# Layer 0's input projections with weights in two parts, in a kernel of two decoder blocks on one core

## The chip, the cores and the metric

The kernel runs on one core of one Trainium2 chip. The metric is the device time of one execution in microseconds. A core has five engines with a queue of their own each: TensorE (PE in the profile; PEld is its weight load), VectorE (DVE), ScalarE (ACT), GpSimd (POOL) and SyncE (SP), which here only issues transfers. They wait for each other by semaphores.

## The reference, cut to what matters

A sequence of 256 tokens with 1024 features goes through a first block of two layers and a second block of one layer, everything in float32. The change touches layer 0 of the first block:

```python
h = rms_norm(x, norm_g)
a_u, a_v, a_g, b_q, b_k, b_v, b_g, m_q, m_g = split_cols(h @ w_in, EVEN_SPLITS)   # 1024 -> 4096
q = rms_norm(b_q.reshape(Bz, S, 8, 2, 32), b_qnorm)    # the same for k, then partial rope on both
o_b = rms_norm(diff_attention(q, k, v, lam), b_subln) * (1.0 - lam_init)
y_b = o_b.reshape(Bz, S, 512) * jax.nn.silu(b_g)
y_m = memory_attention(m_q, mem_n, m_wkv, m_qnorm, m_knorm) * jax.nn.silu(m_g)
y_a = chunked_sgu(gelu(a_u), gelu(a_v), a_ws, a_bs, a_vnorm) * jax.nn.silu(a_g)
return x + jnp.concatenate([y_a, y_b, y_m], axis=-1) @ w_out
```

Layer 1 has the same skeleton with a convolution and a sparse attention. The second block has a wide input projection (1024 to 7168), retention and a linear recurrence, two output projections, and a feed-forward part of 1024 to 6144 and 3072 to 1024.

## The kernel before

Activations lie as 256 tokens in two row tiles of 128 partitions (`rows`, `h_rows`, `x`) or, turned on TensorE, as eight feature tiles of 128x256 (the sources of a projection: `h_whole`, `y_whole`, `mem_t`, `h_t`, `y_t`). A weight matrix is cut into halves of 1024x256 (8 KB per partition); a half comes from memory as two quarters of 512 KB.

There are two kinds of halves. A **whole** half stays float32 in one buffer and is multiplied in one product, which the profile records as two matmuls (L489). A **split** half is held in two parts of a shorter type, an upper part `w_hi` and a low part `w_lo`, as its source is, and each product is three matmuls (L490 to L492): upper by upper, and each low part by the other's upper part. To make a split half, SP loads a quarter into `raw` (four slots), ScalarE rounds it into `w_hi` (L1005), GpSimd subtracts, `w_lo = raw - w_hi`, in four operations of 256 columns (L1993); only the very last half's low part is VectorE's (L1963). `split_to(n)` on ScalarE and GpSimd (L995, L1982) makes all split halves up to number n, so a call is a place in the engine's order. Split halves have three slots of two buffers; the next quarter is loaded when the low part of the quarter four before is done (L979).

In the first block all halves are whole (`WHOLE`, L85), in a ring of five slots (`w_whole`); SP loads half j when half j-5 has been multiplied (L961 to L966). `HALVES` (L87), the split ones, are the second block's. `h_whole`, `y_whole`, `mem_t` and the five slots lie in the same memory that later holds `h_t`, the six buffers of the split slots and part of what follows; so the second block's first split halves wait until the last whole halves in their place have been multiplied (`slot_left`, L424).

Layer 0 on TensorE (L634 to L690): turn the normed memory and project it (kv0), turn the normed x into `h_whole`, then b_q, b_k, m_qg0 and b_v, each two halves, with small turns between them. Before b_k TensorE waits for the normed memory keys (mk0), before m_qg0 for the normed and rotated q, before b_v for k. Those norms are VectorE's (`grouped_norm`, L1404, and `rope`): squares, sums, a mean (L1395); GpSimd takes the reciprocal root (L2001); then VectorE scales (L1412, L1415) and rotates (L1426 to L1431). GpSimd's whole order is a list of twenty roots (`NORMS`); before a root it makes the split halves up to the level that VectorE had reached in program order when it marked the mean (`norm_level`).

Then come twenty units of attention (`layer_units`). TensorE multiplies scores for two units ahead, VectorE takes row minima (L1545, L1549), ScalarE the exponentials (L1084), TensorE turns them (L622), ScalarE copies them (L1097), TensorE multiplies by the values (L629). Between these steps TensorE does a slice of the fill: the eight halves of a_v, a_u, a_g and b_g in 64 steps, evenly over the twenty units. The norm of a_v falls among the first units. After the units follow the layer's output projection (out0), layer 1, and the norm x2, with which the second block begins.

Of the kernel before, what the change touches and what calls it, by code (L numbers as in the profile page):

```python
# [27 lines left out]
WHOLE_SLOTS = 2 * SPLIT_SLOTS - 1  # L28
# [45 lines left out]

BESIDE_NORM = {"dq": 3, "dk": 2, "mq1": 3, "kc": 4}
# [4 lines left out]
def out_halves(layer):  # L80
# [4 lines left out]
WHOLE = (both_of(["kv0", "b_q", "b_k", "m_qg0", "b_v"] + L0_FILL) + out_halves(0)  # L85
         + both_of(["kv1"]) + CONV_IN + both_of(["d_q", "dkv1", "m_qg1", "cmp_w1", "dkv2", "c_g", "d_g"]) + out_halves(1))
HALVES = (both_of(["x_lru0", "x_lru1", "r_q", "r_k", "y_lru0", "y_lru1", "r_v0", "r_v1", "g_ret0", "g_ret1"]  # L87
# [3 lines left out]
          + both_of([f"down{FFN_STEPS - 1}"]))  # L91

# [6 lines left out]
               ("up_g0", 1): (8, 9)}  # L99

# [130 lines left out]
def build(nc, early_d, late_d, positions_d, x_d, mem_d, blocks_d, out_d):  # L231
# [6 lines left out]
    with ExitStack() as ctx:  # L238
# [13 lines left out]
        with ExitStack() as first_layers:  # L252
            h_whole, y_whole = ([first_layers.enter_context(nc.sbuf_tensor(n, [P, KT, S], F32))]
                                for n in ("h_whole", "y_whole"))
            mem_t = [first_layers.enter_context(nc.sbuf_tensor("mem_t", [P, KT, S], F32))]
            w_whole = first_layers.enter_context(nc.sbuf_tensor("w_whole", [P, WHOLE_SLOTS, HALF], F32))
# [84 lines left out]
        whole_landed = [sem(f"whole_landed{i}") for i in range(WHOLE_SLOTS)]  # L341
        w_hi_ready = sem("w_hi_ready")
        w_lo_ready = sem("w_lo_ready")
        w_lo_last = sem("w_lo_last")
        SRC = ([f"x2_{j}" for j in range(4)] + [f"ret_y{j}" for j in range(4)]
# [51 lines left out]

        def wait_half(eng, half):
            if half in whole_index:
                turn, i = divmod(whole_index[half], WHOLE_SLOTS)  # L400
                eng.wait_ge(whole_landed[i], 32 * (turn + 1))
            elif half in late_index:
                turn, i = divmod(late_index[half], LATE_WHOLE_SLOTS)
                eng.wait_ge(late_landed[i], 32 * (turn + 1))
            elif half == HALVES[-1]:
                eng.wait_ge(w_lo_last, 2)
            else:
                eng.wait_ge(w_lo_ready, 2 * (half_index[half] + 1))

        def split_part(w, q):  # L410

            return w[q // 2 % SPLIT_SLOTS][:, q % 2 * QUARTER:(q % 2 + 1) * QUARTER]

        def half_view(half, cols=HC):
            if half in whole_index:
                parts = [w_whole[:, whole_index[half] % WHOLE_SLOTS, :]]
            elif half in late_index:
                parts = [w_late[:, late_index[half] % LATE_WHOLE_SLOTS, :]]
            else:
                parts = [w[half_index[half] % SPLIT_SLOTS][:, :] for w in (w_hi, w_lo)]  # L420
            return [w.rearrange("p (k n) -> p k n", n=cols) for w in parts]


        def slot_left(eng, part):  # L424
            if part > 0:
                last = max(j for j in whole_done if j % WHOLE_SLOTS == part - 1)
                eng.wait_ge(*whole_done[last])
            else:
                eng.wait_ge(*whole_done[whole_index[("kv1", 1)]])
# [22 lines left out]
        def _(pe):  # L452
# [22 lines left out]
            def level():  # L475

                return begun[0] if begun[0] else -LEAD
# [169 lines left out]
            project("b_k", h_whole)  # L647
# [3 lines left out]
            project("m_qg0", h_whole)  # L651
# [3 lines left out]
            project("b_v", h_whole)  # L655
# [34 lines left out]
            layer_units(0, UNITS0, 0, operands0, (s for name, half in FILL[0] for s in rows_piece(name, half, h_whole)))  # L690
# [262 lines left out]
        def _(sp):  # L953
# [7 lines left out]
            for j in range(len(WHOLE)):  # L961
                if j >= WHOLE_SLOTS:
                    sp.wait_ge(*whole_done[j - WHOLE_SLOTS])
                for n in range(2):
                    sp.dma_start(w_whole[:, j % WHOLE_SLOTS, n * QUARTER:(n + 1) * QUARTER],
                                 blocks_d[2 * j + n]).then_inc(whole_landed[j % WHOLE_SLOTS], 16)  # L966

            def load_late(j):
                if j >= LATE_WHOLE_SLOTS:
                    sp.wait_ge(*late_done[j - LATE_WHOLE_SLOTS])  # L970
                for n in range(2):
# [19 lines left out]
        def _(act):  # L991
# [3 lines left out]
            def split_to(n):  # L995

                while split[0] < min(n, len(HALVES)):
                    j = split[0]
                    if j >= SPLIT_SLOTS:
                        act.wait_ge(*half_done[j - SPLIT_SLOTS])  # L1000
                    else:
                        slot_left(act, 2 * j)
# [185 lines left out]
            def gate_conv(i):  # L1188
                if i == CONV_END + 8:
# [11 lines left out]
            split_to(LEAD)  # L1201
# [121 lines left out]
        def _(vec):  # L1323
# [135 lines left out]
            odd_sources("x0_", h_whole[0], E("l0_norm"))  # L1459
# [315 lines left out]
            split_to(LEAD)  # L1775
            norm_rows("x2", x, h_rows)
            sources_lo("x2_", h_t, L("norm1"))
# [182 lines left out]

            for q in (2 * len(HALVES) - 2, 2 * len(HALVES) - 1):
                vec.wait_ge(w_hi_ready, q + 1)
                V.tensor_tensor(split_part(w_lo, q), raw[:, q % RAW_SLOTS, :], split_part(w_hi, q).bitcast(F32),  # L1963
                                ALU.subtract).then_inc(w_lo_last, 1)
# [13 lines left out]
        def _(pool):  # L1978
# [3 lines left out]
            def split_to(n):  # L1982

                while split[0] < min(n, len(HALVES) - 1):
                    j = split[0]
                    for q in (2 * j, 2 * j + 1):
                        pool.wait_ge(w_hi_ready, q + 1)
                        if j < SPLIT_SLOTS:
                            slot_left(pool, 2 * j + 1)
# [5 lines left out]
                    split[0] += 1  # L1995
# [132 lines left out]
```

## Time and profile before

| what | value |
|---|---|
| runs (us) | 1005.62, 1009.14, 1001.96; median 1005.62 |
| the profiled execution: time / span | 1001.88 / 1000.1 us |
| mean granted TensorE clock | 0.979 of full speed |
| PE / PEld busy | 927.4 (93%) / 837.5 (84%) |
| DVE / ACT / POOL busy | 440.8 (44%) / 331.1 (33%) / 439.6 (44%) |
| POOL in 40 slices, tenths | 0040000100011000004699678894260598999992 |

Busy shares are of the whole span. The span is 1.8 us shorter than the execution's own time; what lies around it is not profiled. The slices are 25 us each: GpSimd is almost idle in the first block (slices 1 to 18) and near full in the last quarter, where the chain that ended last runs along its low parts (22% of the span).

### The profile page before, as it was taken

The numbers are of one execution on the slowest core, as the hardware profiler recorded it, in microseconds if no ns is written. First come the engines' busy times: TensorE is split into PE (matmuls) and PEld (weight loads), VectorE is DVE, ScalarE is ACT, GpSimd is POOL, SyncE is SP. The second block draws the span as 40 slices with busy tenths as digits, with TensorE's granted clock in tenths as the row PEclk, the third lists the DMA queues.
The fourth block names the chain that finished last, engine by engine and source line by source line (L and its number), as shares of the span: only waits on it lengthen the run. The fifth ranks groups of instructions, "written<-read, shape, count | busy, mean of one in ns | idle before, by whom it ended". The sixth has DMA issues, their size and how long they took to land.

```text
span 1000.1 us, 14943 instructions
## 1 busy us (share of the span) xinstructions
PE 927.4 (93%) x5860; PEld 837.5 (84%) x5860; DVE 440.8 (44%) x943; ACT 331.1 (33%) x612; POOL 439.6 (44%) x561
## 2 busy tenths in 40 slices
PE   4999999999999998999998998899999998999995
PEld 4888778788888877877898997898988998899894
DVE  1443465522588788621894327501121444232133
ACT  3201343202001154521444665343110442443441
POOL 0040000100011000004699678894260598999992
PEclk9999989999999898999999999899999999999999
DMA  8453222234334411142444345252614255555551
GB/s 339 150 167 127 85 85 85 85 126 168 126 131 159 175 43 43 44 183 70 184 160 149 114 161 190 99 186 80 252 46 165 85 176 164 188 184 182 183 185 46
DMA packets 37637, 139.33 MB, mean 139 GB/s; under 512 B 4288, under 2 KB 4288, under 8 KB 37312
## 3 DMA queue, kind: packets, MB, share of 16 engines
q1 hardware_dynamic: 37424, 136.97, 39.9%
q10 hardware_dynamic: 144, 1.41, 0.3%
q8 instruction: 46, 0.75, 0.3%
q14 instruction: 23, 0.19, 0.1%
HBM read 137.32 MB, written 1.05 MB: 138 GB/s over the span
## 4 chain that ended last, share of the span: by engine, by line
PE 23%; POOL 23%; issue 2%; DVE 2%; ACT 1%; DMA 1%; DVEq 0%; ACTq 0%; POOLq 0%
POOL w_lo L1993 22%; PE psum L489 7%; PE psum L490 5%; PE psum L491 5%; PE psum L492 5%; DVE y_lo L1383 1%; DMA raw<-in_blocks 1%; POOL rstd L2001 0%; PE psum L553 0%; ACT w_hi L1005 0%; DVE h_rows L1974 0%; ACT act_tmp L1066 0%; ACT rows L1258 0%; DVE h_lo L1357 0%; PE psum L544 0%
## 5 line engine op out<-in xcount | busy, mean ns | idle before, releaser
L1993 POOL TENSOR_TENSOR w_lo<-raw,w_hi 128x256 fp32r<-128x256 f32 x536 | 404.2, 794 | 155.3 <-PE psum L489 79.6
L489 PE MATMUL psum<-w_whole,h_whole 128*128 128x256 f32 (+1 forms) x960 | 223.3, 387 | 1.9 <-ACT h_whole L1043 1.1
L490 PE MATMUL psum<-h_hi,w_hi 128*128 128x256 f32 x704 | 202.4, 287 | 11.1 <-POOL w_lo L1993 10.3
L2001 POOL TENSOR_TENSOR rstd<-mean_sq,minus_half 128x2 f32<-128x2 f32 (+4 forms) x20 | 35.0, 1752 | 400.3 <-DVE mean_sq L1395 400.3
L489 PEld LDWEIGHTS psum<-w_whole,h_whole 128*128 128x128 f32 x960 | 180.2, 195 | 27.1 <-issue 2.8
L491 PE MATMUL psum<-h_lo,w_hi 128*128 128x256 f32 x704 | 201.1, 286 | 0.0
L492 PE MATMUL psum<-h_hi,w_lo 128*128 128x256 f32 x704 | 201.0, 285 | 0.0
L1005 ACT ACTIVATE w_hi<-raw 128x1024 fp32r<-128x1024 f32 x136 | 139.5, 1055 | 123.2 <-DMA raw<-in_blocks 83.0
L490 PEld LDWEIGHTS psum<-h_hi,w_hi 128*128 128x128 f32 x704 | 137.0, 195 | 13.5 <-issue 13.5
L491 PEld LDWEIGHTS psum<-h_lo,w_hi 128*128 128x128 f32 x704 | 137.0, 195 | 0.1
L492 PEld LDWEIGHTS psum<-h_hi,w_lo 128*128 128x128 f32 x704 | 136.9, 194 | 0.0
L1084 ACT ACTIVATE logits<-psum,neg_max 128x128 f32<-128x128 f32 (+2 forms) x96 | 38.0, 400 | 64.7 <-DVE neg_max L1549 48.4
L489 PE MATMUL psum<-w_whole,y_whole 128*128 128x256 f32 x256 | 56.1, 380 | 1.9 <-DVE y_whole L1366 1.9
L490 PE MATMUL psum<-w_hi,h_hi 128*128 128x256 f32 x192 | 55.4, 288 | 1.2 <-POOL w_lo L1993 1.2
L489 PEld LDWEIGHTS psum<-w_whole,y_whole 128*128 128x128 f32 x256 | 48.6, 190 | 8.7 <-ACT y_whole L1040 2.3
L491 PE MATMUL psum<-w_lo,h_hi 128*128 128x256 f32 x192 | 54.4, 283 | 0.0
L492 PE MATMUL psum<-w_hi,h_lo 128*128 128x256 f32 x192 | 54.4, 283 | 0.0
L1499 DVE SCALAR_TENSOR_TENSOR h_rows<-rows,early,h_rows 128x256 f32<-128x256 f32 x120 | 52.9, 482 | 2.1
L1935 DVE TENSOR_SCALAR rows<-psum,attention 128x256 f32<-128x256 f32 x24 | 11.9, 539 | 82.0 <-PE psum L492 82.0
L1076 ACT ACTIVATE rows<-psum 128x512 f32<-128x512 f32 (+1 forms) x20 | 11.6, 578 | 100.6 <-PE psum L489 93.5
L490 PE MATMUL psum<-w_hi,y_hi 128*128 128x512 f32 x96 | 37.9, 395 | 2.4 <-POOL w_lo L1993 2.0
L490 PEld LDWEIGHTS psum<-w_hi,h_hi 128*128 128x128 f32 x192 | 36.8, 192 | 1.6 <-issue 1.5
(270 smaller groups left out, 1257.3 us busy)
## 6 DMA issues: line engine op xcount, KB each, us to landing
raw<-in_blocks SPq DMA_DIRECT2D x136, 512.0 KB, 3.5
w_whole<-in_blocks SPq DMA_DIRECT2D x96, 512.0 KB, 4.4
w_late<-in_blocks SPq DMA_DIRECT2D x20, 512.0 KB, 4.4
early<-in_early SPq DMA_DIRECT2D x1, 1647.0 KB, 7.3
attention<-in_late ACTq DMA_DIRECT2D x1, 1380.0 KB, 7.8
rows<-in_mem SPq DMA_DIRECT2D x2, 512.0 KB, 3.5
x<-in_x SPq DMA_DIRECT2D x1, 1024.0 KB, 9.4
out_x<-h_rows SPq DMA_DIRECT2D x2, 512.0 KB, 2.6
```

The costliest lines, as they stand in the source:

```text
L489: return nc.tensor.matmul(out, lhs[0], rhs[0], start=start, stop=stop, skip_group_check=shared_bank)
L490: nc.tensor.matmul(out, lhs[0], rhs[0], start=start, stop=False, skip_group_check=shared_bank)
L491: nc.tensor.matmul(out, lhs[0], rhs[1], start=False, stop=False, skip_group_check=shared_bank)
L492: return nc.tensor.matmul(out, lhs[1], rhs[0], start=False, stop=stop, skip_group_check=shared_bank)
L1005: nc.scalar.activation(split_part(w_hi, q), raw[:, q % RAW_SLOTS, :], ACT.Copy).then_inc(w_hi_ready, 1)
L1076: proj.freed(nc.scalar.activation(dst[:, :, c], bank_of((name, half)).rearrange("p (t n) -> p t n", t=T)[:, :, 0:cols[half]], ACT.Copy), ( ...
L1084: ins = nc.scalar.activation(logits[:, i % 3, u.seg(t)], psum[:, SCORE_BANK + score.slot(i), u.seg(t)], ACT.Exp, bias=neg_max[:, i % 4, t: ...
L1383: src_lo.mark(V.tensor_tensor(pair[1][at], src, pair[0][at].bitcast(F32), ALU.subtract), name, vec)
L1499: ins = V.scalar_tensor_tensor(dst, src, w, dst, ALU.mult, ALU.add)
L1935: ins = V.tensor_scalar(dst, src, w, L("ffn_conv_b")[:, f:f + 1], ALU.mult, ALU.add)
L1993: ins = nc.gpsimd.tensor_tensor(lo[:, at], full[:, at], hi[:, at].bitcast(F32), ALU.subtract)
L2001: rstd_ready.mark(nc.gpsimd.tensor_tensor(rstd[:, n % 2, 0:width], mean_sq[:, n % 2, 0:width], minus_half[:, 0:width], ALU.pow), name, pool)
```

## The change

Layer 0's sixteen input halves (b_q, b_k, m_qg0, b_v and the eight of the fill) become split halves. Their source is `h_t` in two parts: ScalarE makes all four upper parts and VectorE all four low parts, where each engine made two of the four whole ones. The low parts of three of the sixteen are VectorE's: that of b_k's second half ahead of mk0's turn-in, those of m_qg0's and b_v's second halves between the marks of q's and k's mean and the wait for the root. The other thirteen are GpSimd's, in `split_to` ahead of its roots. The memory of the first block is one tensor of ten blocks; whole halves use a ring of five of them (9, 4, 5, 6, 7), kv0 uses blocks 9 and 0, and split slot 0 (blocks 2 and 3) stays free of whole halves. SP's order becomes: kv0, the 32 quarters of layer 0, the whole halves up to layer 1's, four more quarters, then the halves of layer 1's output projection. The second block's first split half is made among layer 1's units, and only it, no longer the second, is ahead of x2's root on GpSimd.

```diff
+LOW_BESIDE_NORM = {"q": ("m_qg0", 1), "k": ("b_v", 1)}
-WHOLE = (both_of(["kv0", "b_q", "b_k", "m_qg0", "b_v"] + L0_FILL) + out_halves(0)
+L0_SPLIT = both_of(["b_q", "b_k", "m_qg0", "b_v"] + L0_FILL)
+WHOLE = (both_of(["kv0"]) + out_halves(0)
...
-HALVES = (both_of(["x_lru0", ...
+HALVES = (L0_SPLIT + both_of(["x_lru0", ...
+WHOLE_RING = [9, 4, 5, 6, 7]
+WHOLE_BLOCK = [9, 0] + [WHOLE_RING[j % len(WHOLE_RING)] for j in range(len(WHOLE) - 2)]
+def split_slot(j):
+    return (j + 2) % SPLIT_SLOTS
+VECTOR_LO = [("b_k", 1), ("m_qg0", 1), ("b_v", 1), HALVES[-1]]
...
             def level():
-                return begun[0] if begun[0] else -LEAD
+                if begun[0] <= len(L0_SPLIT):
+                    return min(begun[0], len(L0_SPLIT) - LEAD) if begun[0] else -LEAD
+                return begun[0]
...
-            project("b_q", h_whole)
+            project("b_q", h_t)
...
 # SyncE
+            def load_whole(j):
+                ahead, block = whole_ahead(j), WHOLE_BLOCK[j]
+                if ahead is not None:
+                    sp.wait_ge(*whole_done[ahead])
+                elif 2 <= block < MEM_BLOCK:
+                    last = max(i for i in range(len(L0_SPLIT)) if split_slot(i) == (block - 2) // 2)
+                    sp.wait_ge(*half_done[last])
...
                 if q >= RAW_SLOTS:
-                    sp.wait_ge(w_lo_ready, q - RAW_SLOTS + 1)
+                    sp.wait_ge(*low_parts(q - RAW_SLOTS))
...
+                if q == 2 * len(L0_SPLIT) - 1:
+                    for j in range(2, whole_index[("out1_r", 0)]):
+                        load_whole(j)
+                if q == 2 * len(L0_SPLIT) + RAW_SLOTS - 1:
+                    for j in range(whole_index[("out1_r", 0)], len(WHOLE)):
+                        load_whole(j)
...
 # ScalarE
+            split_to(2)
             copy_chunk("kv0", mkv[:, 0])
-            even_sources("x0_", h_whole[0], E("l0_norm"))
+            sources_hi("x0_", h_t, E("l0_norm"))
+            split_to(SPLIT_SLOTS)
...
             def gate_conv(i):
+                if i == 20:
+                    split_to(len(L0_SPLIT) + 1)
...
 # VectorE
+            def own_low_parts(half):
+                for q in (2 * half_index[half], 2 * half_index[half] + 1):
+                    vec.wait_ge(w_hi_ready, q + 1)
+                    V.tensor_tensor(split_part(w_lo, q), raw[:, q % RAW_SLOTS, :], split_part(w_hi, q).bitcast(F32),
+                                    ALU.subtract).then_inc(w_lo_vector, 1)
...
                 if name in BESIDE_NORM:
                     taps(BESIDE_NORM[name])
+                if name in LOW_BESIDE_NORM:
+                    own_low_parts(LOW_BESIDE_NORM[name])
...
-            odd_sources("x0_", h_whole[0], E("l0_norm"))
+            split_to(SPLIT_SLOTS)
+            sources_lo("x0_", h_t, E("l0_norm"))
...
+            own_low_parts(("b_k", 1))
             turn_in("mk0", mk_t[:, 0])
...
-            split_to(LEAD)
+            split_to(len(L0_SPLIT) + 1)
             norm_rows("x2", x, h_rows)
+            split_to(len(L0_SPLIT) + LEAD)
             sources_lo("x2_", h_t, L("norm1"))
...
 # GpSimd
-                while split[0] < min(n, len(HALVES) - 1):
+                while split[0] < min(n, len(HALVES)):
                     j = split[0]
+                    split[0] += 1
+                    if HALVES[j] in VECTOR_LO:
+                        continue
```

## Rows read from the trace of the kernel before

**Rows 1.** Busy time by stretch, units and a piece: us, engines' busy (x), PEclk, DMA.

```profile
127.00:187.00 60.00, 59.64 (x348) 51.11 (x348) 30.72 (x94) 25.31 (x82) 0.00 (x0) 0.96 0.26 89
...
127.40:131.00 3.60, 3.60 (x13) 3.26 (x14) 2.57 (x9) 2.74 (x10) 0.00 (x0) 0.50 0.00 0
```

**Rows 2.** TensorE in order of time: start, us, what xcount [idle before <-releaser].

```profile
34.75 14.05 PE L489 MATMUL psum<-w_whole,h_whole 128*128 128x256 f32 x64 [1.09 <-ACT h_whole L1043]
48.64 0.60 PE L553 MATMUL psum<-early,attention 128*128 128x128 f32 x4
...
62.89 1.04 PE L553 MATMUL psum<-early,rows 128*128 128x128 f32 x8
...
77.61 1.09 PE L553 MATMUL psum<-early,rows 128*128 128x128 f32 x8
...
92.35 0.60 PE L553 MATMUL psum<-early,rows 128*128 128x128 f32 x4
...
127.36 0.90 PE L622 MATMUL psum<-early,logits 128*128 128x128 f32 x3 [4.05 <-ACT logits L1084]
```

**Rows 3.** GpSimd in order of time: roots (L2001) and low parts (L1993).

```profile
52.91 5.43 POOL L2001 TENSOR_TENSOR rstd<-mean_sq,minus_half 128x32 f32<-128x32 f32 x1 [8.37 <-DVE mean_sq L1395]
...
197.36 2.90 POOL L2001 TENSOR_TENSOR rstd<-mean_sq,minus_half 128x16 f32<-128x16 f32 x1 [74.78 <-DVE mean_sq L1395]
...
294.93 3.13 POOL L2001 TENSOR_TENSOR rstd<-mean_sq,minus_half 128x16 f32<-128x16 f32 x1 [42.44 <-DVE mean_sq L1395]
...
467.65 5.52 POOL L1993 TENSOR_TENSOR w_lo<-raw,w_hi 128x256 fp32r<-128x256 f32 x8 [8.28 <-PE psum L489]
```

**Rows 4.** VectorE in order of time: layer 0's norms, and x2's mean.

```profile
36.97 0.23 DVE L1472 TENSOR_SCALAR cos<-cos 128x128 f32<-128x128 f32 x1
...
42.59 0.17 DVE L1395 TENSOR_SCALAR mean_sq<-sumsq 128x8 f32<-128x8 f32 x1
...
49.35 0.69 DVE L1441 COPY attention<-psum 128x512 f32<-128x512 f32 x1 [2.65 <-PE psum L553]
...
52.59 0.18 DVE L1395 TENSOR_SCALAR mean_sq<-sumsq 128x32 f32<-128x32 f32 x1
58.44 1.22 DVE L1412 TENSOR_TENSOR rows<-rows,rstd 128x1024 f32<-128x1024 f32 x1 [5.67 <-POOL rstd L2001]
...
79.82 0.69 DVE L1408 TENSOR_TENSOR scratch<-rows 128x512 f32<-128x512 f32 x1
...
470.93 0.22 DVE L1395 TENSOR_SCALAR mean_sq<-x_sums 128x2 f32<-128x2 f32 x1 [2.50 <-ACT act_tmp L1066]
```

**Rows 5.** TensorE in order of time, block 2: 49 split matmuls, first and last.

```profile
541.20 0.28 PE L492 MATMUL psum<-h_hi,w_lo 128*128 128x256 f32 x1
...
546.96 0.28 PE L492 MATMUL psum<-h_hi,w_lo 128*128 128x256 f32 x1
```

**Rows 6.** ScalarE in order of time: sources, table load, upper parts, sources in two parts.

```profile
32.12 1.71 ACT L1043 ACTIVATE h_whole<-psum,early 128x256 f32<-128x256 f32 x4
39.56 1.28 ACT L1108 ACT_TABLE_LOAD   x1 [5.74 <-DVE sin L1473]
...
460.63 2.00 ACT L1005 ACTIVATE w_hi<-raw 128x1024 fp32r<-128x1024 f32 x2 [12.81 <-PE psum L489]
...
476.17 3.49 ACT L1031 ACTIVATE h_hi<-psum,attention 128x256 fp32r<-128x256 f32 x8 [5.38 <-PE psum L553]
```

**Rows 7.** TensorE in order of time: block 2's first split matmul.

```profile
480.85 0.36 PE L490 MATMUL psum<-h_hi,w_hi 128*128 128x256 f32 x1 [0.39 <-issue]
```

**Rows 8.** VectorE beside GpSimd: order of time, and line L1963 by itself.

```profile
294.82 2.71 DVE L1499 SCALAR_TENSOR_TENSOR h_rows<-rows,early,h_rows 128x256 f32<-128x256 f32 x6
...
488.21 0.67 DVE L1799 TENSOR_SCALAR scratch<-scratch 128x8 f32<-128x8 f32 x1
...
528.72 1.10 DVE L1431 TENSOR_TENSOR rows<-rows 128x512 f32<-128x512 f32 x1
...
L1963 DVE TENSOR_TENSOR w_lo<-raw,w_hi x2: 1630/1655/1680, 974.1 to 977.1; 128x1024 fp32r<-128x1024 f32 x2
```

More of the change, by code:

```diff
@@ L91, with whole_ahead @@
           + both_of([f"down{FFN_STEPS - 1}"]))
+MEM_BLOCK = 8
+WHOLE_RING = [9, 4, 5, 6, 7]
+WHOLE_BLOCK = [9, 0] + [WHOLE_RING[j % len(WHOLE_RING)] for j in range(len(WHOLE) - 2)]
+WHOLE_TURN = [WHOLE_BLOCK[:j].count(b) for j, b in enumerate(WHOLE_BLOCK)]
+def split_slot(j):
+    return (j + 2) % SPLIT_SLOTS
+def whole_ahead(j):
+    return max([i for i in range(j) if WHOLE_BLOCK[i] == WHOLE_BLOCK[j]], default=None)
 LATE_WHOLE = both_of(["lru_w", "lru_o0", "lru_o1", "mix_out0", "mix_out1"])
@@ L252, in build @@
         with ExitStack() as first_layers:
[L253 to L256, printed above, removed]
+            first = first_layers.enter_context(nc.sbuf_tensor("first", [P, 10, HALF], F32))
+            h_whole, y_whole, mem_t = ([first[:, b, :].rearrange("p (k s) -> p k s", k=KT)] for b in (0, 1, MEM_BLOCK))
         h_t = (sb("h_hi", [P, KT, S], F32R), sb("h_lo", [P, KT, S], F32R))
@@ L396, in build, with low_parts @@
         stored = sem("stored")
+        def low_parts(q):
+            mine = HALVES[q // 2] in VECTOR_LO
+            ahead = sum((h in VECTOR_LO) == mine for h in HALVES[:q // 2])
+            return (w_lo_vector if mine else w_lo_ready), 2 * ahead + q % 2 + 1
         def wait_half(eng, half):
             if half in whole_index:
-                turn, i = divmod(whole_index[half], WHOLE_SLOTS)
-                eng.wait_ge(whole_landed[i], 32 * (turn + 1))
+                j = whole_index[half]
+                eng.wait_ge(whole_landed[WHOLE_BLOCK[j]], 32 * (WHOLE_TURN[j] + 1))
             elif half in late_index:
@@ L419, in half_view, with block_left, slot_left @@
             else:
-                parts = [w[half_index[half] % SPLIT_SLOTS][:, :] for w in (w_hi, w_lo)]
+                parts = [w[split_slot(half_index[half])][:, :] for w in (w_hi, w_lo)]
             return [w.rearrange("p (k n) -> p k n", n=cols) for w in parts]
[L424 to L429, printed above, removed]
+        def block_left(eng, block):
+            eng.wait_ge(*whole_done[max(j for j, b in enumerate(WHOLE_BLOCK) if b == block)])
+        def slot_left(eng, j, part):
+            if len(L0_SPLIT) <= j < len(L0_SPLIT) + SPLIT_SLOTS:
+                block = 2 + 2 * split_slot(j) + part
+                if block in WHOLE_RING:
+                    block_left(eng, block)
         def out_ring(c):
@@ L654, in _ @@
                 turn_pair(f"k{j}", lambda a, t: rows[:, t, 2048 + (2 * j + a) * P:2048 + (2 * j + a + 1) * P])
-            project("b_v", h_whole)
+            project("b_v", h_t)
             normed.wait(pe, "mq0")
@@ L687, in layer_units @@
                     pass
-            layer_units(0, UNITS0, 0, operands0, (s for name, half in FILL[0] for s in rows_piece(name, half, h_whole)))
+            layer_units(0, UNITS0, 0, operands0, (s for name, half in FILL[0] for s in rows_piece(name, half, h_t)))
             pe.wait_ge(ws_ready, 1)
@@ L960, in _ @@
             sp.dma_start(positions[:, :], positions_d).then_inc(loaded["positions"], 16)
-            for j in range(len(WHOLE)):
-                if j >= WHOLE_SLOTS:
-                    sp.wait_ge(*whole_done[j - WHOLE_SLOTS])
+            def load_whole(j):
[5 more added lines that the diff above has]
+                    sp.wait_ge(*half_done[last])
                 for n in range(2):
-                    sp.dma_start(w_whole[:, j % WHOLE_SLOTS, n * QUARTER:(n + 1) * QUARTER],
-                                 blocks_d[2 * j + n]).then_inc(whole_landed[j % WHOLE_SLOTS], 16)
+                    sp.dma_start(first[:, block, n * QUARTER:(n + 1) * QUARTER],
+                                 blocks_d[2 * j + n]).then_inc(whole_landed[block], 16)
+            for j in range(2):
+                load_whole(j)
             def load_late(j):
@@ L1959, in _ @@
             split_to(len(HALVES))
[L1961 to L1964, printed above, removed]
+            own_low_parts(HALVES[-1])
             for t in range(T):
@@ L1994, in split_to @@
                         ins.then_inc(w_lo_ready, 1)
-                    split[0] += 1
             link(nc.gpsimd.memset(minus_half[:, :], -0.5))
```

34 lines of the change are left out of this document (17 added, 17 removed).

## The prediction

> **What bounds the kernel now.** I read the stretches first [rows 1]: in layer 0's attention units TensorE is busy for 59.64 of 60 us, so that time there is a sum of its matmuls. Then TensorE's order of time in the projections ahead of the units [rows 2]: b_q from 34.75 to 48.64, b_k to 62.89, m_qg0 to 77.61, b_v to 92.35, each with a turn (four to eight transposes) before the next. No row there has an idle time in brackets; the reader is to see that, and then that it proves little. VectorE's own order of time [rows 4] has the norm of q and k run beside the next projection: q's mean at 52.59, the root on GpSimd from 52.91 for 5.43 us [rows 3], four more us of scaling and rope from 58.44, and the turn of q on TensorE at 62.89. The chain of norms needs about 62.89 to 77.61 = 14.7 us a round, and so does TensorE. Whoever makes TensorE alone faster here gets nothing for b_k and m_qg0.
>
> **The matmuls.** A whole half is 32 recorded matmuls: b_q's two halves take 48.64 - 34.75 = 13.89, so 6.95 a half [rows 2]. A split half is 48 of a third kind: the 48 steps from 541.20 to 546.96 take 5.76 [rows 5]. Each half gains 1.19, sixteen 19.0. I take that in full where TensorE is the bound (b_q, b_v, the eight fill halves) and at nothing for b_k and m_qg0, for the chain above.
>
> **What is added.** Per half: two upper parts on ScalarE, 2.0 us (the row of 460.63, [rows 6]), and on GpSimd eight low-part operations, 5.52 us alone (the row of 467.65, [rows 3]), or on VectorE two of 1.22 alone (the 128x1024 operation of 58.44, [rows 4]) and 1.66 beside GpSimd [rows 8]. Thirteen halves go to GpSimd, three to VectorE. Neither is dear as a sum: ScalarE and GpSimd have room. What counts is place. The reader is to compare VectorE's operations on SBUF with and without low parts on GpSimd: a small one takes 0.23 alone at 36.97 [rows 4] and 0.67 at 488.21 [rows 8]; the 128x512 one at 528.72 takes 1.10 [rows 8], that of 79.82 took 0.69 [rows 4]. They alternate, one of GpSimd to one of VectorE, so one half of eight low-part operations costs VectorE about 8 x 0.45 = 3.6, if VectorE has SBUF work at that moment. Three halves fall so:
>
> Start. Sources in two parts: block 2 needs 480.85 - 476.17 = 4.68 from ScalarE's first source to the first split matmul [rows 6, 7]; layer 0 now needs 34.75 - 32.12 = 2.63. **+2.05**. b_q: -2.4, done at 48.3. Its own low parts have since the start of kv0's projection and are no issue.
>
> b_k's first half. Its upper part follows the sources on ScalarE (32.12 + 3.49 = 35.6), so GpSimd runs it from 36.7 to 42, just where VectorE makes the rotary angles in operations of about 0.25: +3.4. The mean of mk0, 42.59, comes at 47.9, its norm (3.5 later) at 51.4, and TensorE, done with b_q at 48.3, waits 3.1. ScalarE's Sin (39.56) waits for the angles as well, 5.3 later, and b_k's second upper part behind it is ready at 51.0, just in time.
>
> q. VectorE's low part of b_k's second half, 2.45, stands ahead of mk0's turn-in, which had waited 2.65 for TensorE (at 49.35, [rows 4]): that cover is gone, since mk0 itself is late. Turn-in at 54.5, +5.2. The root is lengthened by the low part beside it: dq's, with conv taps beside it, took 3.13 where y_b's took 2.90 alone [rows 3], so +0.24. When the root ends, GpSimd takes m_qg0's first half at once, while VectorE scales q: nine SBUF operations meet eight, +3.8. q is normed 5.2 + 0.24 + 3.8 = **+9.3** late; TensorE, through b_k at 63.4, waits 8.5 us and turns at 72.2.
>
> k. The same again: +0.24 and +3.4. Besides, the low part of b_v's second half needs a slot that m_qg0's first half leaves at 79 (three slots), then ScalarE's copy and upper part (0.6 + 2.0); it ends near 84.2, 1.5 past the root. k is turned 9.3 + 0.24 + 3.4 + 1.5 = **+14.4** late.
>
> b_v: -2.4, but after such an idle time the granted clock is low: after 4 idle us before 127.36 it was 0.50 for 3.6 us [rows 1, 2], the lower of the two levels (1.2 GHz). At half speed half of such a stretch is lost: **+1.8**. The end of b_v: 14.4 - 2.4 + 1.8 = **+13.8**.
>
> Units. Eight halves x 1.19 = **-9.5**. VectorE's a_v norm, over which TensorE idled 4.05 us (at 127.36, [rows 2]), gets GpSimd's next half beside its last three operations: **+1.4**. Upper parts on ScalarE (2.0 per 2.5 units) delay an exponential, but TensorE has units issued two ahead; I take that at nothing, up to +5 if that cover fails. Supply: a half per 6 to 7 us from GpSimd, one needed per 12 us (eight from 92.35 to 187).
>
> SP. Raw quarters wait on the low parts of four before, whole halves of the output projection behind them wait for the last two splits of their slots; these end with the fill, a dozen us before they are read: nothing, at most a DMA of 4 us. The whole ring keeps five.
>
> Before x2. x2's root waited for a low half: the mean was there at 471.15, the half ended at 473.17 [rows 3, 4], and the root follows in GpSimd's order. Now only the first half is ahead of it, long done; the second runs after the root, beside VectorE's two scalings: -2.0 + 1.0 = **-1.0**. The first half's new place in layer 1's last units costs at most a few alternations there, nothing to +1.
>
> **Sum:** +13.8 - 9.5 + 1.4 - 1.0 = **+4.7**. The profiled execution took 1001.88 (span 1000.1); the runs 1005.62, 1009.14 and 1001.96 lie mostly above, the mean of the four is 1004.65. 1004.65 + 4.7 = **1009**.
>
> **A rule against the change.** Low parts "beside the root" rest on VectorE getting at SBUF while GpSimd's root runs. In the trace six taps of conv with two SBUF operands ran from 294.82 at 0.45 each inside dq's root of 3.13 us [rows 3, 8]: the root does not keep them out. The Trainium skill, SBUF — State Buffer, section Who interferes with whom, says that a VectorE instruction with two SBUF inputs and a GpSimd instruction that reads SBUF block each other, the second until the first has finished. By that, the low parts of m_qg0 and b_v would begin only after roots of 5.4 us, and the sum would be that of the third rival below. The trace speaks against it for roots, and for it in the alternation with low parts.
>
> **Rivals.**
> 1. GpSimd's halves do not meet VectorE's chain, or VectorE's waits hide them. Then the three terms of 3.4 to 3.8 and most idle times fall: start +2.05, q about +2, k +2.8, b_v's end +0.4, then -9.5 and x2's -2: about -11, **994**. For it: TensorE's gain is sure where it is the bound, and the placing of three halves under roots takes 16 us from GpSimd. Against it: the program order on GpSimd (root of q, then that half, then root of k) puts the work exactly behind the roots, and the alternation has no exception in the rows. Chance 0.18.
> 2. Slower: the units don't give back. In them the exponentials wait behind ScalarE's upper parts and VectorE behind GpSimd, so that the round of exp, turn and values is the bound and TensorE idles. It decides if the twenty units take as long as now in spite of less fill: +13.8 + 1.4 - 1.0 = +14, **1019**. For it: before 127.36 one late exponential already stopped TensorE. Against it: VectorE and ScalarE are half idle there [rows 1]. Chance 0.2.
> 3. A root locks VectorE out (the mechanism above): q's low part comes 2.45 later, k's 1.0, +3.4 more: **1013**. Chance 0.07.
> My forecast: 0.52; the rest, 0.03, outside all.
>
> **Numbers.** About 1%, 10 us, is what a measurement of this kernel can tell from no change. Faster than 994.6: half of rival 1 and some tail, 0.13. Slower than 1014.7: rival 2, some of 3 and the forecast's tail, 0.25. Between: 0.62. The range, 994 to 1019, takes in rivals 1 and 2 to their middles. The forecast's own is 1003 to 1015: the alternation at 0.3 to 0.5 per pair and the units' +5.
>
> **What would show it.** Right: in TensorE's order of time, idle rows ahead of the turns of mk0, q and k (3, 8 and 7 us), released by VectorE's norm; small VectorE operations near 0.7 us beside GpSimd's low parts from 37 to 42 and after each root; split halves at 5.76; units some 8 us shorter; x2's root straight after its mean. Wrong: those turns without idle time (rival 1), idle rows all through the units (rival 2), a low part on VectorE of over 5 us or one starting at a root's end (rival 3), or a wait of TensorE for GpSimd's low parts, which I have at nothing.

## The result, and the profile after

The changed kernel took 1012.87 us (median of nine runs, 1010.82 to 1015.03), the kernel before 1005.62 (nine runs, 1001.58 to 1009.14): a ratio of 1.0086 (95% interval 1.0067 to 1.0105), so slower by about 1%. Forecast were 1009 us and a range of 994 to 1019. The profiled execution took 1011.08, its span is 1009.3, so 9.2 longer than the span before.

Selected rows of TensorE in order of time show where it went (start, us, instruction, in brackets the idle time before and who ended it):

```profile
17.47 15.74 PE L520 MATMUL psum<-first 128*128 128x256 f32 x64 [1.99 <-DMA first<-in_blocks]
38.62 0.36 PE L521 MATMUL psum<-w_hi,h_hi 128*128 128x256 f32 x1 [2.12 <-DVE h_lo L1408]
53.33 0.66 PE L584 MATMUL psum<-early,attention 128*128 128x128 f32 x4 [1.48 <-DVE attention L1475]
73.11 1.11 PE L584 MATMUL psum<-early,rows 128*128 128x128 f32 x4 [7.62 <-DVE rows L1491]
93.77 1.97 PE L584 MATMUL psum<-early,rows 128*128 128x128 f32 x8 [6.54 <-DVE rows L1491]
107.65 0.60 PE L584 MATMUL psum<-early,rows 128*128 128x128 f32 x4
140.50 0.90 PE L653 MATMUL psum<-early,logits 128*128 128x128 f32 x3 [4.87 <-ACT logits L1131]
142.91 0.69 PE L660 MATMUL psum<-rows,probs_t 128*128 128x64 f32 x2 [1.51 <-ACT probs_t L1144]
```

Against [rows 2], b_q begins 3.9 late, mk0's turn 4.7, q's 10.2, k's 16.2, b_v's end 15.3. The brackets that were empty before hold 1.48, 7.62 and 6.54 us, and VectorE's norm ends each. The twenty units then give 6.2 back (turn of the layer's first output at 199.18, before at 190.05), and from there to the end the distance stays at 8.4 to 9.5.

GpSimd and VectorE around q's root, in order of time:

```profile
59.72 5.43 POOL L2061 TENSOR_TENSOR rstd<-mean_sq,minus_half 128x32 f32<-128x32 f32 x1 [8.03 <-DVE mean_sq L1453]
65.23 7.68 POOL L2054 TENSOR_TENSOR w_lo<-raw,w_hi 128x256 fp32r<-128x256 f32 x8
...
61.56 2.36 DVE L1441 TENSOR_TENSOR w_lo<-raw,w_hi 128x1024 fp32r<-128x1024 f32 x2 [1.99 <-ACT w_hi L1052]
65.18 1.23 DVE L1472 TENSOR_TENSOR rows<-rows,rstd 128x1024 f32<-128x1024 f32 x1 [1.26 <-POOL rstd L2061]
66.44 2.23 DVE L1475 SCALAR_TENSOR_TENSOR rows<-rows,early 128x512 f32<-128x512 f32 x2
68.70 0.69 DVE L1486 TENSOR_TENSOR rope_tmp<-rows,early 128x128 f32<-128x128 f32 x1
```

VectorE's own low parts stand inside the root, at the 2.36 us that two of them take with GpSimd idle (at 53.88), and the root keeps its 5.43 us of [rows 3]. Behind it GpSimd starts m_qg0's first half at once, and VectorE's nine operations up to q's mark (65.18 to 73.06) take 7.9 us.

### The profile page after: what moved, and what is told of

Its sections match the earlier page's. It is cut to its first block, busy times and chain, and to the rows that moved or that the text cites. A ratio compares the mean times of both kernels' runs of the same rounds, so it can differ in the third digit from the quotient of the medians.

```text
span 1009.3 us, 15614 instructions
## 1 busy us (share of the span) xinstructions
PE 915.8 (91%) x6116; PEld 839.1 (83%) x6116; DVE 464.5 (46%) x953; ACT 363.4 (36%) x648; POOL 519.9 (52%) x665
## 4 chain that ended last, share of the span: by engine, by line
PE 50%; POOL 25%; DVE 10%; issue 9%; ACT 3%; DMA 2%; SPq 0%; DVEq 0%; ACTq 0%; POOLq 0%
POOL w_lo L2054 23%; PE psum L520 23%; PE psum L521 7%; PE psum L522 7%; PE psum L523 7%; PE psum L660 2%; PE psum L642 2%; POOL rstd L2061 1%; PE psum L584 1%; DMA first<-in_blocks 1%; PE psum L653 1%; DVE y_lo L1434 1%; DMA raw<-in_blocks 1%; ACT w_hi L1052 1%; PE psum L776 1%
## 5 line engine op out<-in xcount | busy, mean ns | idle before, releaser
L2054 POOL TENSOR_TENSOR w_lo<-raw,w_hi 128x256 fp32r<-128x256 f32 x640 | 484.5, 796 | 127.4 <-ACT w_hi L1052 126.6
L520 PE MATMUL psum<-first 128*128 128x256 f32 (+1 forms) x960 | 219.1, 386 | 5.8 <-DMA first<-in_blocks 2.0
L1052 ACT ACTIVATE w_hi<-raw 128x1024 fp32r<-128x1024 f32 x168 | 171.9, 1054 | 132.8 <-DMA raw<-in_blocks 100.5
L520 PEld LDWEIGHTS psum<-first 128*128 128x128 f32 x960 | 181.5, 195 | 31.9 <-issue 4.4
L521 PE MATMUL psum<-w_hi,h_hi 128*128 128x256 f32 x448 | 132.1, 295 | 3.2 <-DVE h_lo L1408 2.1
L522 PE MATMUL psum<-w_lo,h_hi 128*128 128x256 f32 x448 | 129.0, 288 | 0.0
L523 PE MATMUL psum<-w_hi,h_lo 128*128 128x256 f32 x448 | 128.9, 288 | 0.0
L521 PEld LDWEIGHTS psum<-w_hi,h_hi 128*128 128x128 f32 x448 | 88.4, 197 | 4.6 <-DVE h_lo L1408 2.3
L522 PEld LDWEIGHTS psum<-w_lo,h_hi 128*128 128x128 f32 x448 | 88.2, 197 | 0.1
L523 PEld LDWEIGHTS psum<-w_hi,h_lo 128*128 128x128 f32 x448 | 88.1, 197 | 0.0
```

The costliest lines, as they stand in the source:

```text
L520: return nc.tensor.matmul(out, lhs[0], rhs[0], start=start, stop=stop, skip_group_check=shared_bank)
L521: nc.tensor.matmul(out, lhs[0], rhs[0], start=start, stop=False, skip_group_check=shared_bank)
L522: nc.tensor.matmul(out, lhs[0], rhs[1], start=False, stop=False, skip_group_check=shared_bank)
L523: return nc.tensor.matmul(out, lhs[1], rhs[0], start=False, stop=stop, skip_group_check=shared_bank)
L1052: nc.scalar.activation(split_part(w_hi, q), raw[:, q % RAW_SLOTS, :], ACT.Copy).then_inc(w_hi_ready, 1)
L2054: ins = nc.gpsimd.tensor_tensor(lo[:, at], full[:, at], hi[:, at].bitcast(F32), ALU.subtract)
```

## The experiments

Positions on TensorE are taken from x0's turn where kernels are compared, because kv0's projection ahead of it took 14.05 us in some of the profiles and 15.7 or more in others (see the last section). Where one time is given without a ratio, the kernel ran once; what is read from it are places in its trace.

**1 and 2: leave out GpSimd's, then VectorE's low parts.** In the first, GpSimd's loop over the columns does two columns for m_qg0's and b_v's first halves; in the second VectorE's three halves do two:

```diff
-                        for c in range(0, QUARTER, LO_COLS):
+                        cut = HALVES[j] in (("m_qg0", 0), ("b_v", 0))
+                        for c in range(0, 2 if cut else QUARTER, LO_COLS):
...
+                    n = QUARTER if half == HALVES[-1] else 2
```

> The changed kernel, but GpSimd's low parts of m_qg0's and b_v's first halves are cut to two columns per quarter (the rest of those low parts is left out). My theory, alternation: the nine VectorE operations between q's root and q's turn (7.9 us in the changed kernel) need 4.1 again, so q's turn comes at about 69.3 in place of 73.11; k's chain loses 3.4 more and the transfer of b_v's quarters no longer waits, so b_v's own low part ends inside k's root and k's turn comes at 85 in place of 93.77; end of the span about 1000 (-9). Rival, something else slows VectorE there (upper parts of ScalarE, transfers): its operations stay at 0.7 to 0.8 us, q's turn stays at 73, the end at 1008 to 1010.

Measured: q's turn 36.3 us after x0's where the changed kernel has 40.1, so 3.7 earlier (forecast 3.8); k's 7.7 earlier (forecast 8.8), the first layer's output 7.4 earlier. The time was 1003.92 (span 1001.8). VectorE's first rotary operation is back to its length, 0.29 for the 0.69 above:

```profile
65.59 0.29 DVE L1486 TENSOR_TENSOR rope_tmp<-rows,early 128x128 f32<-128x128 f32 x1
```

So half of the loss at k's turn is two GpSimd halves behind two roots. One part of the theory fell: VectorE's low part beside k's root did not get inside it. It starts 4.7 us after k's mean as in the changed kernel, when its upper part is there, and ends 1.6 past the root. The span gains 7.5, not 9: the x0 turn itself came 2.2 earlier, and 2.1 of the 9.6 that this makes at the first layer's output were lost again, nearly all in the second block.

> The changed kernel, but VectorE's three own low parts in layer 0 (b_k's, m_qg0's, b_v's second halves) are cut to two columns per quarter (the rest is left out). My theory: the one ahead of mk0's turn-in is on the path and gives 2.3 us at q's turn (70.8 in place of 73.11), the one beside q's root gives nothing, the one beside k's root gives the 2 us by which it ran past the root, so k's turn comes at 89.5 in place of 93.77; end 1005 (-4.3). Rival, the root keeps VectorE's low parts out: then q's turn gains 2.3 more, 68.5. Rival, waits of VectorE for the upper parts hide all of it: q's turn at 73.

Measured: q's turn 2.1 earlier, k's 3.2, the time 1007.49. The low part ahead of mk0's turn-in is on the path, the one beside q's root costs nothing, the one past k's root 1.1, half of what I gave it: cut to two columns, the second of them still waits for its upper part, until 0.9 past the root. Of these 3.2, 1.3 went at once: b_v ran at a mean granted clock of 0.80 where it had 0.89, after a shorter idle time (4.66 for 6.54 us).

**3 and 4: one GpSimd operation to one of VectorE?** Same kernel, GpSimd's operations for those two halves wider (1024 columns), then narrower (128):

```diff
+                        cols = 1024 if HALVES[j] in (("m_qg0", 0), ("b_v", 0)) else LO_COLS
+                        for c in range(0, QUARTER, cols):
+                            at = slice(c, c + cols)
```

> The changed kernel, but GpSimd makes the low parts of m_qg0's and b_v's first halves in operations of 1024 columns, two to a half, not of 256, eight to a half. Everything is computed. If the two engines alternate one operation to one, then after q's root two of VectorE's nine operations wait about 2.5 us each, the other seven run alone: the nine take 8.5 to 9.5 us (7.9 with 256 columns, 4.1 with none). If they share the memory by the amount of data, it stays at 7.9. If a wide operation yields more of the time, 5 to 6.

> The changed kernel, but GpSimd makes the low parts of m_qg0's and b_v's first halves in operations of 128 columns, sixteen to a half. Everything is computed. If the two engines alternate one operation to one, each of VectorE's nine operations after q's root waits for a GpSimd operation of half the length, so the nine take 6 us (7.9 with 256 columns), q's turn comes 1.9 us earlier and k's 3.5. If they share the memory by the amount of data, 7.9 and no change. GpSimd's half then takes 8 us or more and TensorE may wait for it at the start of m_qg0.

VectorE with 1024 columns beside it (the first four lines), then with 128:

```profile
65.28 1.23 DVE L1472 TENSOR_TENSOR rows<-rows,rstd 128x1024 f32<-128x1024 f32 x1 [1.25 <-POOL rstd L2062]
66.54 5.45 DVE L1475 SCALAR_TENSOR_TENSOR rows<-rows,early 128x512 f32<-128x512 f32 x2
72.02 0.29 DVE L1486 TENSOR_TENSOR rope_tmp<-rows,early 128x128 f32<-128x128 f32 x1
73.28 0.29 DVE L1491 TENSOR_TENSOR rows<-rope_tmp 128x128 f32<-128x128 f32 x1
```

```profile
63.23 1.23 DVE L1472 TENSOR_TENSOR rows<-rows,rstd 128x1024 f32<-128x1024 f32 x1 [1.26 <-POOL rstd L2062]
64.49 1.69 DVE L1475 SCALAR_TENSOR_TENSOR rows<-rows,early 128x512 f32<-128x512 f32 x2
66.21 0.43 DVE L1486 TENSOR_TENSOR rope_tmp<-rows,early 128x128 f32<-128x128 f32 x1
68.51 0.43 DVE L1491 TENSOR_TENSOR rows<-rope_tmp 128x128 f32<-128x128 f32 x1
```

The nine take 8.3 us with two wide operations, 7.9 with eight, 5.7 with sixteen narrow ones, 4.1 with none (experiment 1). The wide ones hold up just two of VectorE's operations (5.45 for 1.29), and everything behind them runs alone; the narrow ones hold up nearly all, by less each (the first rotary operation by 0.14). That is alternation by operation, and what VectorE waits grows with the length of GpSimd's operation: against 4.1 us alone the nine lose about 2.1 for each of two wide ones, 0.42 each beside 256 columns, 0.18 each beside 128. Sharing by amount of data would have left 7.9. As a repair the narrow version is worth little: q's turn comes 2.1 earlier (forecast 1.9), but k's 0.9 (forecast 3.5) and b_v's end 0.8. Its half took 8.87 us for 7.68, TensorE waited 1.32 for it at the start of m_qg0, and VectorE's low part beside k's root started 7.5 us after the mean, not 4.7. Its span is 2.8 us shorter than the changed kernel's (time 1008.28), and 2.0 of that is the earlier x0 turn.

The Trainium skill, SBUF — State Buffer, section Who interferes with whom, says that a VectorE instruction with two SBUF inputs and a GpSimd instruction that reads SBUF contend, and that the later one is blocked until the other has finished. For low parts the trace agrees: with wide operations VectorE's first scaling, begun at 66.54, ended at 69.25, behind the end of GpSimd's operation at 68.70 (alone it takes 0.65). For the root the trace differs: two VectorE low parts with both inputs in SBUF ran inside it at 2.36, so the measurement decides there.

**5: both halves on VectorE beside the root.** GpSimd gets nothing between the roots:

```diff
-LOW_BESIDE_NORM = {"q": ("m_qg0", 1), "k": ("b_v", 1)}
+LOW_BESIDE_NORM = {"q": "m_qg0", "k": "b_v"}
-VECTOR_LO = [("b_k", 1), ("m_qg0", 1), ("b_v", 1), HALVES[-1]]
+VECTOR_LO = [("b_k", 1)] + both_of(["m_qg0", "b_v"]) + [HALVES[-1]]
...
```

> The changed kernel, but both halves of m_qg0 and of b_v get their low parts on VectorE, between the marks of q's and k's mean and the wait for the root; GpSimd has no low part there. Everything is computed. My theory: two low parts (4.8 us) fit inside a root of 5.43, the chains after the roots run at 4.1 us, q's turn at 69.3, k's at 85, the end of b_v at 97 (107.65 in the changed kernel); profiled span about 999 to 1000, so equal to the kernel before within 0.3%. Rival 1, the root keeps VectorE out or is lengthened by it: q's turn at 74 and k's at 93, time 1009 to 1013. Rival 2, the upper part of the second half comes too late in the root: q's turn at 71 to 72, time 1004 to 1008.

1004.68 us, ratio 0.9991 (0.9972 to 1.001): the loss is gone. From x0's turn, q's turn is 2.8 earlier and k's 6.0, somewhat less than worked out, since four low parts beside a root lengthen it from 5.43 to 6.41 (the row is shown with the next kernel). TensorE still idled 4.86 and 2.47 us ahead of q's and k's turns.

**6: turns one projection later.** Experiment 5, and each turn on TensorE one projection later; VectorE evacuates mk0 behind q's norm, q behind k's, k behind mq0's:

```diff
             project("b_q", h_t)
+            project("b_k", h_t)
             normed.wait(pe, "mk0")
             turn_pair("mk0", lambda a, t: mkv[:, 0, t, a * P:(a + 1) * P])
-            project("b_k", h_t)
+            project("m_qg0", h_t)
             normed.wait(pe, "q")
...
```

> As the kernel with both halves on VectorE, and the turns of mk0, q and k come one projection later on TensorE (after b_k, m_qg0 and b_v), with VectorE's evacuations of them moved behind the norms of q and k. Everything is computed. My theory, that the idle time ahead of those turns is the whole loss of the change: TensorE runs b_q to b_v without idle time at 11.5 us each, k is normed at about 82, before its turn at 89, the units begin at 90 to 91 (before: 92.35) and give their 6 us; the time is 6 to 9 us below the kernel before, 994 to 997 by the profiled span's base, ratio 0.991 to 0.994. The low clock after idle times goes too. Rival 1, low parts come late instead (TensorE waits for VectorE's low parts of m_qg0 or b_v in place of the norms): idle rows of 2 to 4 us at the start of halves, units at 95 to 98, ratio 0.997 to 1.001. Rival 2, mq0's norm ends last: an idle time of 3 to 6 us ahead of mq0's turn, ratio 0.995 to 1.0.

998.74 us, ratio 0.9945 (0.9928 to 0.9962). The brackets of mk0, q and k are empty. What is left (TensorE; below it GpSimd's root for q and VectorE's four low parts beside it):

```profile
73.02 1.04 PE L584 MATMUL psum<-early,rows 128*128 128x128 f32 x8
85.40 1.04 PE L584 MATMUL psum<-early,rows 128*128 128x128 f32 x8
89.81 0.65 PE L584 MATMUL psum<-early,rows 128*128 128x128 f32 x4 [3.37 <-DVE rows L1476]
93.27 2.08 PE L642 MATMUL psum<-attention 64*128 64x256 f32 x8 [2.81 <-DVE k_t L1502]
...
57.03 6.41 POOL L2065 TENSOR_TENSOR rstd<-mean_sq,minus_half 128x32 f32<-128x32 f32 x1 [7.31 <-DVE mean_sq L1453]
56.92 4.69 DVE L1441 TENSOR_TENSOR w_lo<-raw,w_hi 128x1024 fp32r<-128x1024 f32 x4
```

Rival 2 of that expectation was half right: mq0's norm came last, and 6.2 us of TensorE went there, ahead of mq0's turn and, for k's operands that VectorE evacuates behind that norm, ahead of the first unit.

**7: the same order in the kernel before.** Is the gain the order's? The same turns, with mq0's mean inside k's root (as in experiment 8), on whole halves:

> The kernel before the change (layer 0 with whole halves), with the later turns of mk0, q and k and mq0's mean inside k's root. Everything is computed. My theory: there TensorE had no idle time ahead of those turns, so the new order gives at most the 1.0 us ahead of the first unit: ratio 0.997 to 1.001. So the gain of the kernels with later turns is the split halves', set free. Rival: the order itself gives it, and this kernel gains as they do: ratio 0.988 to 0.994.

1005.77 us, ratio 1.0013 (0.9992 to 1.0034). The order alone gives nothing; with whole halves TensorE had no idle time there to give.

**8: mq0's mean inside k's root.** Experiment 6, and mq0's squares, sums and mean stand in VectorE's wait for k's root, its scaling behind k's rope:

```diff
+                if name == "k":
+                    chunk_settled("m_qg0")
+                    early_mean("mq0", heads(rows, 3584, 4, 64))
...
```

> The kernel with the later turns, in which TensorE still idled 3.4 us ahead of mq0's turn, 2.8 us behind it and ran at the low clock for some 3.5 us after that. Here VectorE makes mq0's squares and mean inside k's root, GpSimd's root of mq0 follows k's at once, and the operands are evacuated ahead of the gate. Everything is computed. My theory, that what is left of the loss is the chain of norms in VectorE's order: k's turn stays at about 85.4, mq0's follows without idle time, the units begin at 88.5 (93.3 before), the time falls by 4 to 7 us more, 992 to 995, ratio 0.986 to 0.990. Rival: GpSimd's low parts of a_v's halves, which now begin when mq0's root is done, alternate with k's scaling and rope, k's turn comes 3 us late and half of the gain is lost: ratio 0.990 to 0.993.

996.6 us, ratio 0.9916 (0.9888 to 0.9943): the rival won, in the time and in the cause, not in the place. mq0's root ended early, and GpSimd's next work, a_v's low parts, began at 81.63, just when VectorE scaled and rotated k (7.6 us for 4.1). k's turn still comes 54.3 us after x0's, as in experiment 6; what is late is mq0's scaling behind k's, and TensorE idles 2.86 us ahead of mq0's turn. The first line is this kernel, the second that of experiment 11, where GpSimd is held back:

```profile
81.23 1.84 DVE L1502 SCALAR_TENSOR_TENSOR rows<-rows,early 128x512 f32<-128x512 f32 x2
```

```profile
79.32 1.29 DVE L1510 SCALAR_TENSOR_TENSOR rows<-rows,early 128x512 f32<-128x512 f32 x2
```

**9: ScalarE's upper parts behind its copies.** The changed kernel, and in layer 0's units:

```diff
                 score.freed(ins, i, act)
-                split_to(score.after[i] + LEAD)
+                if i >= len(UNITS0): split_to(score.after[i] + LEAD)
...
                                      ACT.Copy).then_inc(probs_in, 1)
+                if first: split_to(xpose.after[("unit", i)] + LEAD)
```

> The changed kernel, but in layer 0's units ScalarE makes the upper parts of a half behind its copy of the turned exponentials, not ahead of it. Everything is computed. My theory: the 1.51 us that TensorE waited for that copy behind a_v's norm (at 142.91 in the changed kernel) go, and the 4.87 us ahead of it stay, since they are VectorE's norm, whose operations run at the same time as before; ym0's turn 1.5 us earlier against b_v's end (90.0 in place of 91.5 us). Rival, my prediction's term: the low parts on GpSimd lengthen a_v's norm, and nothing moves; another rival: the upper parts, and so the low parts, come late and TensorE waits for GpSimd in the units, 92 to 95 us.

The units took 89.1 us for 91.5 from b_v's end to the first output; the idle time of 1.51 is gone and the one ahead of it is 5.25. Of the 2.4 us, 1.3 are idle time and 1.2 TensorE's busy time, at a mean granted clock of 0.96 for 0.94. The cause shows in the changed kernel's ScalarE, where the upper part of 2.00 us stands between the exponential that TensorE waited for and the copy it waits for next:

```profile
140.48 2.00 ACT L1052 ACTIVATE w_hi<-raw 128x1024 fp32r<-128x1024 f32 x2
142.38 0.47 ACT L1144 ACTIVATE probs_t<-psum 128x384 f32<-128x384 f32 x1
```

The single time, 1012.57, does not show it: kv0 alone took 2.7 longer there than where it runs undisturbed, and 1.0 longer than in the changed kernel's profile.

**10: the x2 part undone.**

```diff
-            split_to(len(L0_SPLIT) + 1)
+            split_to(len(L0_SPLIT) + LEAD)
             norm_rows("x2", x, h_rows)
-            split_to(len(L0_SPLIT) + LEAD)
```

> The changed kernel with one part undone: ahead of x2's norm both of the second block's first two halves are again in GpSimd's order before x2's root. Everything is computed. My theory: the root waits for the second half again, TensorE's idle time ahead of x2's turn is 2.72 us as in the kernel before and not 1.72, and all after it comes 1.0 later. Rival: the 1.0 has another cause (the order of transfers, the first half made among layer 1's units), and the idle time stays at 1.72.

My theory fell, on the other side. The idle time ahead of x2's turn is 0.76, less than the 1.72 of the changed kernel. GpSimd's root and low part and VectorE's scaling in the changed kernel, then with the part undone:

```profile
480.62 0.70 POOL L2061 TENSOR_TENSOR rstd<-mean_sq,minus_half 128x2 f32<-128x2 f32 x1 [55.02 <-DVE mean_sq L1453]
481.40 6.42 POOL L2054 TENSOR_TENSOR w_lo<-raw,w_hi 128x256 fp32r<-128x256 f32 x8
481.43 2.38 DVE L1511 TENSOR_SCALAR h_rows<-x,rstd 128x1024 f32<-128x1024 f32 x2 [0.88 <-POOL rstd L2061]
```

```profile
462.95 5.52 POOL L2053 TENSOR_TENSOR w_lo<-raw,w_hi 128x256 fp32r<-128x256 f32 x8 [37.68 <-PE psum L520]
480.29 0.69 POOL L2060 TENSOR_TENSOR rstd<-mean_sq,minus_half 128x2 f32<-128x2 f32 x1 [11.82 <-DVE mean_sq L1453]
481.09 1.42 DVE L1511 TENSOR_SCALAR h_rows<-x,rstd 128x1024 f32<-128x1024 f32 x2 [0.88 <-POOL rstd L2060]
```

In the kernel before, the half ended 2 us past the mean because it could start only at 467.65 [rows 3]. With the part undone only one such half is left at that point; it starts at 462.95 and is done by 468.47, 11.8 us before the root. To put it behind the root was a loss of 1.0 at x2's turn: it meets VectorE's scalings. By ret_y's turn in the second block most of it is given back: the two kernels are 1.30 apart at x2's turn (482.56 for 483.86), 0.47 at ret_y's (693.93 for 694.40).

**11 and 12: joined.** Experiments 8 and 9 together, and GpSimd begins a_v only when k is normed, its first half in operations of 128 columns; then with experiment 10 too:

```diff
+                    if HALVES[j] == ("a_v", 0):
+                        normed.wait(pool, "k")
+                    cols = LO_COLS // 2 if HALVES[j] == ("a_v", 0) else LO_COLS
...
```

> The kernel with mq0's mean inside k's root, with two repairs: GpSimd begins the low parts of a_v only when k is normed, and those of a_v's first half in operations of 128 columns; and ScalarE's upper parts in layer 0's units come behind its copies. Everything is computed. My theory: k's scaling and rope run at 4.1 us again (7.7 in the kernel before this one), mq0's turn follows k's without idle time, the units begin about 4 us earlier, at 88 where kv0's projection is undisturbed, the 1.5 to 2.4 us behind a_v's norm go: 989 to 992, ratio 0.983 to 0.988. Rival: a_v's low parts now come late and TensorE waits for them at the start of the units, 3 to 6 us: ratio 0.988 to 0.993.

989.75 us, ratio 0.9859 (0.9829 to 0.989). The units begin at 90.03 (forecast 88) with 1.58 us of idle time before them, and the only longer one in them is VectorE's a_v norm (5.25).

> The joined kernel (ratio 0.986), with the second half of the second block again ahead of x2's root on GpSimd. Everything is computed. My theory, from the kernel in which that part alone was undone: the low part runs in GpSimd's idle time before the mean, VectorE's two scalings take 1.42 and not 2.38 us, TensorE's idle time ahead of x2's turn falls from 1.72 to 0.76: 1.0 us less, 988.5 to 990, ratio 0.983 to 0.987, which the times alone can hardly show and the trace can. Rival, that the earlier finish is given back at ret_y, as 0.7 of it was in the changed kernel: the turn of ret_y comes no earlier than in the joined kernel.

990.48 us, ratio 0.9871 (0.9847 to 0.9896): the same as experiment 11 within the intervals. x2's idle time is 0.76 for 1.72, and the 1.0 is still there at the turn of ret_y (0.94 earlier than in experiment 11 ahead of x2's norm, 1.90 at x2's turn, 2.75 at ret_y's), so here it was not given back. Both are faster than the two kernels of this case.

## Why the prediction was right, and where it was not

**Where the norms set the order: right in place, and in size but for two small terms.** From x0's turn to b_q, +2.05 as worked out (ScalarE's first source at 33.94, the first split matmul 4.68 later, as in [rows 6, 7]). The angles beside b_k's first half: from the cast of the positions to mk0's mean 11.24 us, before 7.90, so +3.34 for 3.4. q's turn +10.2, k's +16.2 and b_v's end +15.3 against forecasts of 9.3, 14.4 and 13.8; 1.7 of each is kv0's projection, and without it they are 8.5, 14.5 and 13.6. Experiments 1 and 2 hold the terms apart (3.7 for 3.8 and 4.0 for 3.4 for GpSimd's two halves, 2.1 for 2.4 for VectorE's own). The two terms that missed: a root with two low parts inside was not lengthened (+0.24 each; the last section has when it is), and mk0's turn waited 1.48, not 3.1, because b_q itself ran at the low clock, which the sum had for b_v alone:

```profile
39.00:41.00 2.00, 2.00 (x11) 2.00 (x11) 1.90 (x4) 1.75 (x2) 2.00 (x4) 0.50 0.00 0
```

(Busy times in a stretch of 2 us; the third figure from the end is the granted clock, 0.50, the level of 1.2 GHz, behind idle times of 1.31 and 2.12.) m_qg0 also ran partly at that level (0.83 over 73.1 to 93.8), hidden in k's chain. Two rows were read loosely. That of 488.21 is a 128x8 operation, and one of that shape takes 0.17 alone (42.59, [rows 4]), so its wait is 0.50, not 0.44; and b_q's row does hold an idle time, 1.09 [rows 2]. Nothing hangs on either.

**The units: the term that was mis-sized.** -9.5 + 1.4 = -8.1 forecast, -6.2 measured. TensorE's busy time fell by 8.7, close to 9.5, the rest at the low clock behind a_v's stall. The idle time rose by 2.5, and not as the +1.4 had it: a_v's scalings take 1.23 and 1.29 as before, no low part beside them. 0.8 is TensorE arriving earlier at the same wait (4.87 for 4.05), 1.5 is the upper part on ScalarE ahead of a copy, which I had "at nothing, up to +5 if that cover fails". It failed once, and experiment 9 shows it.

**x2: right number, wrong reason.** -1.0 came (idle 1.72 for 2.72). I took -2.0 for the order on GpSimd and +1.0 for the scalings; by experiment 10 the -2.0 comes from the half being ready to start early, and the new order only adds the +1.0. That the two made the forecast -1.0 is luck.

**The sum: too low.** +4.7 forecast, +9.2 between the two profiles. Of the difference 1.7 is kv0, 1.9 the units, and about 1.0 is x2's gain given back in two places: the distance grows by 0.36 in layer 1's units, where the second block's first half now has its low part (I had nothing to +1 for that), and by 0.68 from rq's turn to ret_y's, where TensorE waits once for GpSimd's low parts, 4.79 us for 4.34. In the medians the change costs 7.25.

**The rivals.** The first (no meeting of the halves, 994) is out: every meeting took place. The second (units do not give back, 1019) held for 1.9 of the 8.1 us. The third (a root locks VectorE out) is out by the low part at 61.56; that its 1013 is the measured median is chance.

## What to carry to other kernels

Making TensorE faster in a stretch where another engine's chain is as long as TensorE's turns the gain into idle time, unless the turn that waits for the chain is moved behind the next piece of work; here that order was worth nothing before the change, and about 0.5% with it, 0.75% together with mq0's mean inside k's root. In these traces what the idle helper engine did "for free" was paid by VectorE's work on SBUF, one instruction for one instruction: look for what starts at the end of each root, and hold it or do it inside the root on the waiting engine; cutting it finer alone brought 0.8 us here. Where a piece of work is put behind a wait, look at when its inputs are ready now, not when they were in the kernel before.

## What the runs showed of the hardware

- VectorE's copies and scalings out of PSUM did not take part in the alternation: q's evacuation took 1.42 for two in experiment 8 (87.59, beside low parts) as it did alone in experiment 6 (81.83), while scalings from SBUF beside low parts took 2.23 for 1.29.
- A root of 5.43 us on GpSimd is unchanged by two low parts of VectorE inside it that begin 1.8 us after it, and 6.41 with four that begin with it; the low parts take the same in both. By experiment 5 it is the beginning that counts: beside k's root (75.80, 6.40 us) only two low parts begin with it (75.69, 2.42), the other two at 81.08. The row behind the prediction's +0.24 fits: its taps begin with dq's root (294.82 and 294.93, [rows 3, 8]).
- kv0's projection has the same instructions in all kernels with the changed layout, and took 14.05 us in six of their twelve profiles and about 1.7 to 2.7 longer in the other six. In the changed kernel's profile the granted clock is 0.50 from 19 to 21 us, behind the idle time of 1.99 shown above, with 4 matmuls a microsecond where it is 6 to 7 later; the other five have the same slow pace there, but their rows give a clock of 1.00, so that the clock is the cause in them is likely, not shown. The two profiles of the old layout have the short one. Whether the layout makes the long one likelier stays open; it is one reason why single times of experiments differ by 2 to 3 us without cause in the edit.
